# The second square of each up-projection result, moved from ScalarE to VectorE in a one-core encoder step

### What is the reference?

```python
def _ffn(h, g, w_up, w_down):
    a = jax.nn.relu(_rmsnorm(h, g) @ w_up)
    return h + (a * a) @ w_down
```

### Which lines change?

`square_hi` loses its second instruction; ACT signals `ff["hi"]` after the first. `square_lo` gets a new first instruction: DVE multiplies `ff_r` by itself in place, a float32 product of 128 x 288, and waits on a new semaphore `ff["a"]` for it to be written. The subtraction is unchanged. All 128 squares (32 pairs with four each) are treated so.

```diff
             def square_hi(i):
                 act.wait_ge(up_s["r"], i + 1)
-                nc.scalar.activation(ff_part(0, i), ff_r[i % 3][:], ACT.Square)
-                nc.scalar.activation(ff_r[i % 3][:], ff_r[i % 3][:], ACT.Square).then_inc(ff["hi"], 1)
+                nc.scalar.activation(ff_part(0, i), ff_r[i % 3][:], ACT.Square).then_inc(ff["hi"], 1)
...
             def square_lo(i):
                 out = ff_r[i % 3]
                 dve.wait_ge(ff["hi"], i + 1)
+                nc.vector.tensor_tensor(out[:], out[:], out[:], ALU.mult).then_inc(ff["a"], 1)
+                dve.wait_ge(ff["a"], i + 1)
                 nc.vector.tensor_tensor(ff_part(1, i), out[:], ff_part(0, i).bitcast(F32), ALU.subtract).then_inc(ff["lo"], 1)
```

### What did one profiled run look like?

The page is one execution under the profiler, slowest core; times in us unless marked ns, Lnnn a source line. Parts: engine busy times, 40 slices in busy tenths (PEclk is TensorE's granted clock), DMA queues, the critical chain, the costliest instruction groups (busy, mean ns, idle before and its releaser), DMA issues.

```text
span 2160.3 us, 32943 instructions
## 1 busy us (share of the span) xinstructions
PE 1993.2 (92%) x13077; PEld 1949.7 (90%) x13077; DVE 1307.1 (61%) x2325; ACT 931.6 (43%) x1883; POOL 379.2 (18%) x350
## 2 busy tenths in 40 slices
PE   7998999999999999999999888999988888999898
PEld 7998999999889899999999778998888888888898
DVE  6674444444556565544345797666668777666665
ACT  6445555454545454432234443333334433333332
POOL 0000000000000000000000464433333434444420
PEclk9999999999999999999999999999998999999999
DMA  6433212121365433542232122222222132222212
GB/s 178 104 95 87 66 50 78 49 84 42 103 203 188 149 107 101 169 134 81 78 113 81 49 78 79 69 79 70 64 73 79 59 98 63 75 72 76 79 69 98
DMA packets 210221, 198.07 MB, mean 92 GB/s; under 512 B 15374, under 2 KB 188430, under 8 KB 209557
## 3 DMA queue, kind: packets, MB, share of 16 engines
q1 hardware_dynamic: 210069, 195.96, 29.5%
HBM read 166.42 MB, written 29.51 MB: 91 GB/s over the span
## 4 chain that ended last, share of the span: by engine, by line
PE 59%; DVE 20%; ACT 8%; issue 8%; POOL 3%; DMA 1%; SPq 0%; ACTq 0%; DVEq 0%; POOLq 0%
PE ps L1368 29%; PE ps L1338 14%; DVE ffm_lo L2251 5%; PE ps L1323 5%; DVE ff_r L2244 4%; DVE ff_r L2240 2%; PE ps L1162 2%; POOL u_sum L950 2%; DVE u_op_lo L2233 2%; DVE w_lo L506 2%; PE ps L1152 1%; ACT u_op_hi L1689 1%; ACT fox_p L1514 1%; PE ps L1352 1%; PE ps L997 1%
## 5 line engine op out<-in xcount | busy, mean ns | idle before, releaser
L1368 PE MATMUL ps<-act_hi,w_hi 128*128 128x384 f32 x1032 | 356.5, 345 | 6.0 <-DVE fox_v L2356 3.5
L1368 PE MATMUL ps<-act_hi,w_lo 128*128 128x384 f32 x1032 | 347.3, 336 | 0.0
L1368 PE MATMUL ps<-act_lo,w_hi 128*128 128x384 f32 x1032 | 346.8, 336 | 0.0
L1323 PE MATMUL ps<-b_op_hi,u_op_hi 128*128 128x288 f32 x896 | 283.2, 316 | 60.8 <-DVE u_op_lo L2233 60.8
L1338 PE MATMUL ps<-ffm_hi,w_hi 128*128 128x288 f32 x960 | 293.8, 306 | 42.4 <-DVE h L2399 42.4
L950 POOL TENSOR_TENSOR u_sum<-u_raw 128x512 f32<-128x512 f32 x160 | 233.1, 1480 | 407.8 <-PE ps L1323 407.8
L1338 PE MATMUL ps<-ffm_hi,w_lo 128*128 128x288 f32 x960 | 292.1, 304 | 0.0
L1338 PE MATMUL ps<-ffm_lo,w_hi 128*128 128x288 f32 x960 | 291.6, 304 | 0.0
L1323 PE MATMUL ps<-b_op_lo,u_op_hi 128*128 128x288 f32 x896 | 277.9, 310 | 0.0
L1323 PE MATMUL ps<-b_op_hi,u_op_lo 128*128 128x288 f32 x896 | 277.1, 309 | 0.0
L506 DVE TENSOR_TENSOR w_lo<-w_raw,w_hi 128x1024 fp32r<-128x1024 f32 (+1 forms) x144 | 168.3, 1169 | 140.9 <-ACT w_hi L488 140.8
(11 more groups left out here) (335 smaller groups left out, 4087.2 us busy)
## 6 DMA issues: line engine op xcount, KB each, us to landing
u_raw<-in_w_up_dram SPq DMA_DIRECT2D x32, 1024.0 KB, 5.3
w_raw<-in_w_down_dram SPq DMA_DIRECT2D x60, 512.0 KB, 3.5
w_raw<-in_w_in_dram SPq DMA_DIRECT2D x44, 512.0 KB, 4.3
merged<-prod SPq DMA_DIRECT2D x48, 192.0 KB, 1.9
prev<-merged SPq DMA_DIRECT2D x48, 192.0 KB, 4.2
foxs_kraw<-in_cache_fox_k_dram SPq DMA_DIRECT2D x8, 1024.0 KB, 5.5
foxs_vraw<-in_cache_fox_v_dram SPq DMA_DIRECT2D x8, 1024.0 KB, 6.0
out_dram<-fin_y SPq DMA_DIRECT2D x9, 512.0 KB, 2.6
```

The source lines that it names most:

```text
L1323: last = nc.tensor.matmul(up_bank(g, x), WO[x][a][:, t, :], BO[x][z][:, t, :], start=(t == 0 and n == 0), stop=(t == HK - 1 and n == 2))
L1368: last = nc.tensor.matmul(bank(b)[:, 0:width], W[k][a][:, t, :], moving[z][:, t, j * width:(j + 1) * width], start=(t == 0 and n == 0), st ...
```

### How fast was the old version?

| | |
|---|---|
| median of 3 runs | 2162.77 us (2162.13 to 2164.94) |
| profiled execution, its own time | 2162.13 us |
| its span | 2160.3 us |
| busy PE, DVE, ACT, POOL | 1993.2, 1307.1, 931.6, 379.2 us |
| mean granted clock of TensorE | 0.961 |
| the ups and downs | from 1212 us to 2118 us of the span |

### Did it help?

The edit cost 2.5% of the run time.

The changed kernel takes 2217.07 us (median; 2214.84 to 2219.82), the kernel before 2162.48 us (2162.13 to 2164.94). The ratio is 1.025 with a 95% interval of 1.0233 to 1.0268: slower by 54.6 us, within the stated range and 5 us under the predicted 2222. The profiled execution took 2214.11 us, its span is 2211.7 us.

What follows compares the result with a forecast made beforehand. VectorE's queue ahead of PE's two restarts was taken to bound the kernel: 12 periods at 3.5 us (42), less 1, plus 14 for adjacent ups, made 55; 5 for the clock gave 60 us, 2222 us, range 2200 to 2246.

Steps and rivals of the forecast that it cites:

- PE's two waits for VectorE: PE's restarts behind `u_op_lo` and the first `h` add: VectorE's added work delays them 1.7 and 1.8 us a period.
- The turns: Beside GpSimd's sums, VectorE's instructions with two SBUF inputs alternate with GpSimd's, 1.47 us per full turn.
- The rival in which every multiplication pays a turn: All 128 multiplications cost 1092 ns each, less 0.82 us at 16 first pairs: 127 us, 2289 us; 7%.
- the hidden adds: Rival: results still run in GpSimd's turns, a first pair costs 0.96 us and not 1.7; 2205 us; 15%.
- the plain price of 0.48 us each: Follow-up runs' rival: each multiplication costs 0.48 us wherever it stands, 31 us for 64; no chance given.
- The cover in the first pair: Last two multiplications of a first pair, 0.96 us uncovered, are covered by two waits for ScalarE and its 0.35 us.
- that rival: ScalarE's relief decides: 0.47 + 0.35 us gained at 16 first pairs, 13 us faster, 2149 us; 4%.
- The price of a multiplication: On VectorE, 0.48 us with GpSimd idle, wait included; bounds 0.38 us and 1.47 us where it takes a turn.
- The clock: TensorE's cheaper periods become rarer after longer idle at restarts: 5 us, bounds nothing and 20 us.
- PE's idle times: Before the two restarts, idle times grow from 2.98 and 2.26 us to about 4.7 and 4.0 us.
- ScalarE's busy time: Sign of the change: with L1694 gone, ScalarE's busy time is 55 us less.
- the adjacent ups in the middle: Part of the adjacent ups' 8 pairs, priced by carrying over 1.75 us a pair: 14 us for all eight.

Runs made afterwards that it cites:

- the halves: Changed kernel's multiplication only in squares 2 and 3, or only in 0 and 1, of each pair, against the kernel before: 2169.37 us (1.0033) and 2219.07 us (1.0268).
- the run with only squares 2 and 3: VectorE multiplies only in squares 2 and 3 of each pair, 0 and 1 as in the kernel before: 2169.37 us, 1.0033 of the kernel before.
- small sums: Kernel before, GpSimd's weight sums cut to 4 of 128 columns from the third pair on: 2030.98 us; same edit in the changed kernel: 2052.01 us.

### Why was the prediction right, and which steps missed?

*Where it bites.* PE's two waits for VectorE, read from the earlier trace rows, are where the time went. 15.75 to 17.41 us and 14.75 to 16.47 us are 1.66 and 1.72 us, where the prediction had 1.7 and 1.8. In the mean of ten periods VectorE's own lengths grew by 1.68 and 1.73 us, the last period, whose second pair has no sums, included. Moving squares from ahead of one of these waits took 35.7 us off the kernel before, which is direct evidence.

*The turns.* In the pairs shown the count of turns held instruction by instruction: 1.07, 1.44, 1.53, 1.40 us for the first four, 0.45 us for the rest once GpSimd was through. What it missed is that in 6 of 14 second pairs multiplication 2 pays a turn as well, 1.52 us. The rival in which every multiplication pays a turn falls (2289 us), as does that of the hidden adds (a first pair costs 1.7 us and not 0.96), and the plain price of 0.48 us each doesn't give the halves: 1.4 and 3.0 us a period by VectorE's lengths (1.0 and 3.3 in the mean), 6.1 and 55.8 us by the medians.

*The cover in the first pair.* Two multiplications were put at nothing, because VectorE waited for ScalarE there. In the run with only squares 2 and 3, `u_op_lo` was not later (7.09 us against 7.13). ScalarE's relief had been priced at nothing elsewhere; with it and without it the changed kernel differs by 2 us, within the spread. The price of that rival was mis-sized, 13 us where 7.2 was measured.

*The price of a multiplication.* 0.45 us alone, and 0.49 us from its start to that of the subtraction behind its wait (1454.73 to 1455.22), as the 0.48 of the earlier trace rows. The Trainium skill's rule (VectorE: DVE Perf Modes, "The DRAIN you can't avoid") that a semaphore after each of a chain of VectorE instructions costs nothing does not fit these rows: without a wait the next instruction starts 0.37 us after the one before (1455.22 to 1455.59), so 0.1 us is the wait's.

*The clock.* A term of 5 us was taken, with bounds of 0 and 20. Usual periods went from 57.89 us at a mean granted clock of 0.91, or 55.78 at 0.97, to 62.0 at 0.89, or 60.6 at 0.92. In the slower kind of period VectorE's two stretches make 3.38 us of the 4.12, and the remaining 0.74 us are in the down step and the first products of the next up. Ten periods cost 3.97 us each, where 3.5 and 0.4 had been forecast. VectorE's lengths account for 3.4 of it, and the mean granted clock of these periods fell from 0.931 to 0.902. That the whole fits is shown; how much of it is the clock by itself was not isolated by a run. In the two runs by halves the same periods grew by 0.5 us less than VectorE's lengths (clock 0.945) and by 0.9 us more (0.897). The term was less sure than 5 us sounds. Nor were the low stretches 3 to 5 us long throughout: behind the first restart in the earlier trace rows the matmuls follow each other at 0.24 us for 6 us (1447.84 to 1453.77), and at 0.13 us after that.

*What was missed.* First, a new wait that the prediction did not name: PE stops 2.78 us for result 2 (`bank_left`, the PSUM bank that the fourth product of the next pair needs). Result 2 comes 5.36 us after the first square work and not 2.46. It cost nothing here, because the fifth product waits for `u_op_lo` anyway. Second, PE's idle times: 4.7 us was split into 2.78 and 0.91 by that stop, and at the second restart 4.0 was forecast and 4.91 measured (5.0 or 5.6 in other periods). PE ran the products between the two faster, in 11.56 us and not 12.49, since a part of the low stretch now falls on the product between the stops. Third, ScalarE's busy time fell by 41.3 us and not 55: neighbouring ScalarE instructions overlap (0.35 us from start to start at 0.44 each), and a busy time counts the overlap once. Fourth, the adjacent ups in the middle cost less than 7 us: from 72.3 to 77.6 us, 5.3 more, and the period ahead of them 2.1 more and not 3.5. The interleaved order there was not worked through, only carried over.

That 2222 came so near to 2217 is in part luck. From the start of the ups to the end the trace has 57.9 us more, where 60 had been forecast: 3 us too many for the middle, and 1 to 2 too few for the ten periods. The rest is the spread of the part ahead of the ups and that of the runs.

### What carries over to other kernels?

Before moving an elementwise instruction to VectorE, find what PE waits for and whether the instruction stands ahead of it in VectorE's queue; ScalarE's 55 us saved were worth 7 at most, since it was not the late one. Beside a busy GpSimd, count turns and not durations: an added instruction costs what it pushes out of the turns, so the first two of four multiplications made nearly all of the 3.4 us that all four cost VectorE a period. And a low part that nobody needs for a whole step belongs behind the instruction that gives a bank back: that move alone was worth 1.6%.

### What did the runs show of the hardware?

VectorE's instructions with two SBUF inputs and GpSimd's alternate, one each, at 1.47 us a round for a GpSimd sum of 128 x 512, whatever the kind of VectorE's instruction (subtraction, multiplication, result); an add with one input in PSUM goes on inside GpSimd's turn at 0.45 us. The Trainium skill (SBUF — State Buffer, "SBUF: two separate sides") calls the port pair that the two engines share an exclusive lock, and the trace agrees and adds what it makes of two queues. With small sums the subtraction's mean was 639 ns and the whole kernel 131.9 us faster, though GpSimd is busy for only 18% of the span. I had not expected the size of that. Nor does a longer stop of PE always mean a lower clock. With squares 2 and 3, PE stood 4.77 us at the second restart, the product behind the first one ran at the full level, and the clock was 0.945 over ten periods. In the changed kernel it stood 4.91 to 5.63 us there, and from the restart for result 2 to the next (1453.61 to 1457.19) the granted clock was 0.59.
